# The order of the expert weight loads in a hybrid diffusion step: down weights behind their own block's gate and up weights

### What does this kernel compute?

```python
D_MODEL = 1024; N_EXPERTS = 64; TOP_K = 8; D_EXPERT = 256; ROUTED_SCALE = 2.5
# w_gate_e, w_up_e: (64, 1024, 256)    w_down_e: (64, 256, 1024)
def moe(h, w_router, b_router, w_gate_e, w_up_e, w_down_e, w_gate_s, w_up_s, w_down_s):
    ...
    gates = jnp.einsum('nk,nke->ne', wk, jax.nn.one_hot(idx, N_EXPERTS, dtype=jnp.float32)).astype(t.dtype)
    act = jax.nn.silu(jnp.einsum('nd,edf->nef', t, w_gate_e)) * jnp.einsum('nd,edf->nef', t, w_up_e) * gates[:, :, None]
    routed = jnp.einsum('nef,efd->nd', act, w_down_e)
    shared = (jax.nn.silu(t @ w_gate_s) * (t @ w_up_s)) @ w_down_s
    return (routed + shared).reshape(B, T, D)
```

### What was edited?

In the first group and in the loop over the others, the loads of `dn` for block u are issued right behind the loads of `gu` for block u. Before, they were issued behind the loads of `gu` for block u+1. The two loads of `dn` behind the loop go. No wait, no buffer and no engine other than SyncE is changed.

```diff
-            late = []
             for u in range(FIXED, BPG):
                 now = [(x, expert_at(slice(x, x + 1))) for x in turns[True][u]]
                 for x, e in now:
                     load_gu(x, None, e)
-                for x, e in late:
+                for x, e in now:
                     load_dn(x, None, e)
-                late = now
             sp.wait_ge(S["passes_ready"], 2)
             with sp.Fori(1, passes * NGRP) as b:
-                late = [(x, expert_at(bass.ds(b * EPG + (x - EPG), 1))) for x in turns[False][-1]]
                 for u in range(BPG):
                     now = [(x, expert_at(bass.ds(b * EPG + x, 1))) for x in turns[False][u]]
                     for x, e in now:
                         load_gu(x, b, e)
-                    for x, e in late:
-                        load_dn(x, b - 1 if u == 0 else b, e)
-                    late = now
-            for x in turns[False][-1]:
-                load_dn(x, passes * NGRP - 1, expert_at(bass.ds(passes * NE + (x - EPG), 1)))
+                    for x, e in now:
+                        load_dn(x, b, e)
```

### What does the profiler show before the change?

The page is one execution under the profiler, slowest core; times in us unless marked ns, Lnnn a source line. Parts: engine busy times, 40 slices in busy tenths (PEclk is TensorE's granted clock), DMA queues, the critical chain, the costliest instruction groups (busy, mean ns, idle before and its releaser), DMA issues.

```text
span 1070.7 us, 12051 instructions
## 1 busy us (share of the span) xinstructions
PE 894.3 (84%) x4264; PEld 536.3 (50%) x4264; DVE 348.4 (33%) x835; ACT 258.6 (24%) x423; POOL 161.0 (15%) x212
## 2 busy tenths in 40 slices
PE   4799899999899895898868878878878989878860
PEld 2478686888898894443323323333333334333320
DVE  1634553666465667111111111111111111111105
ACT  2456424433333331111111011111111111111111
POOL 6200000000000412021011111111011011112112
PEclk9799899999999987999889899889989989989985
DMA  9965776222233415989999999999999999989914
GB/s 347 349 219 192 251 259 156 70 68 69 79 118 125 182 68 207 412 285 386 393 403 392 375 390 379 374 391 363 359 381 353 366 354 389 388 351 396 338 33 180
DMA packets 90474, 299.57 MB, mean 280 GB/s; under 512 B 18372, under 2 KB 40960, under 8 KB 65600
## 3 DMA queue, kind: packets, MB, share of 16 engines
q1 hardware_dynamic: 67600, 263.21, 62.7%
q0 software_dynamic: 14128, 31.27, 10.9%
q10 hardware_dynamic: 8704, 4.54, 1.7%
HBM read 287.16 MB, written 29.63 MB: 296 GB/s over the span
## 4 chain that ended last, share of the span: by engine, by line
PE 53%; DMA 34%; DVE 6%; ACT 2%; issue 2%; POOL 1%; SPq 1%; ACTq 1%; POOLq 0%; DVEq 0%
DMA gu<-in_w_up_e_dram 30%; PE bank L1296 18%; PE bank L962 7%; PE bank L964 7%; PE bank L963 7%; PE bank L1316 4%; PE bank L990 2%; DMA xg<-h_dram,slot_tok 2%; PE bank L1125 1%; PE bank L1031 1%; PE bank L1283 1%; DMA chunk_raw<-in_w_ada_dram 1%; DMA y_dram<-y_sb,slot_row 1%; PE bank L1057 1%; PE bank L1103 1%
## 5 line engine op out<-in xcount | busy, mean ns | idle before, releaser
L1296 PE MATMUL bank<-gu,x_t 128*64 128x512 f32 (+1 forms) x1024 | 322.0, 677 | 87.6 <-DMA gu<-in_w_up_e_dram 86.5
L1296 PEld LDWEIGHTS bank<-gu,x_t 128*64 128x64 f32 (+1 forms) x1024 | 114.3, 168 | 263.7 <-issue 243.9
L1316 PE MATMUL bank<-dn,a_t 128*64 128x512 f32 (+1 forms) x512 | 145.8, 598 | 1.2 <-ACT y_sb L927 1.2
L647 POOL DMA_INDIRECT y_dram<-y_sb,slot_row x40 | 64.0, 1600 | 488.2 <-issue 337.4
L1712 DVE TENSOR_TENSOR act_sb<-silu_sb,bank 128x256 f32<-128x256 f32 x40 | 16.8, 421 | 367.4 <-ACT silu_sb L936 367.4
L936 ACT ACTIVATE silu_sb<-bank 128x256 f32<-128x256 f32 x40 | 15.4, 385 | 369.8 <-PE bank L1296 369.8
L962 PE MATMUL bank<-h_hi,chunk_lo 128*128 128x384 f32 x272 | 96.0, 353 | 0.0
L964 PE MATMUL bank<-h_hi,chunk_hi 128*128 128x384 f32 x272 | 92.4, 340 | 0.0
L963 PE MATMUL bank<-h_lo,chunk_hi 128*128 128x384 f32 x272 | 92.1, 339 | 0.0
L1316 PEld LDWEIGHTS bank<-dn,a_t 128*64 128x64 f32 (+1 forms) x512 | 48.9, 151 | 69.6 <-issue 68.2
L927 ACT ACTIVATE y_sb<-bank,slot_gate 128x512 f32<-128x512 f32 x80 | 50.6, 684 | 124.4 <-PE bank L1316 110.8
(11 more groups left out here) (319 smaller groups left out, 1035.8 us busy)
## 6 DMA issues: line engine op xcount, KB each, us to landing
gu<-in_w_gate_e_dram SPq DMA_DIRECT2D x64, 1024.0 KB, 10.7
gu<-in_w_up_e_dram SPq DMA_DIRECT2D x64, 1024.0 KB, 22.4
dn<-in_w_down_e_dram SPq DMA_DIRECT2D x64, 1024.0 KB, 22.5
chunk_raw<-in_w_ada_dram SPq DMA_DIRECT2D x24, 1024.0 KB, 8.8
chunk_raw<-in_w_in_dram SPq DMA_DIRECT2D x18, 1024.0 KB, 5.4
chunk_raw<-in_w_out_dram SPq DMA_DIRECT2D x4, 1024.0 KB, 4.9
chunk_raw<-in_w_pa_dram SPq DMA_DIRECT2D x2, 1024.0 KB, 5.0
chunk_raw<-in_w_pb_dram SPq DMA_DIRECT2D x2, 1024.0 KB, 5.1
```

The source lines that it names most:

```text
L647: pool.indirect_dma_start(y_dram[:, :], bass.IndirectOffsetOnAxis(ap=slot_row[:, u % UN:u % UN + 1], axis=0), y_sb[u % 2][:, :], None, bou ...
L1296: mm = pe.matmul(bank[2 + u % 2][at_x, :].rearrange("p (g n) -> p g n", g=2), x_t[:, cols], wide[:, :, k, :], start=(k == 0), stop=(k == K ...
L1316: mm = pe.matmul(bank[5 + half][at_x, :], a_t[:, cols], dn[x % RING][:, wc], start=(k == 0), stop=(k == 1))
```

### What were the times without the change?

| | |
|---|---|
| time, median of 3 runs | 1068.91 us (1066.82 to 1069.91) |
| the profiled execution's own time, and its span | 1072.45 us, 1070.7 us |
| PE busy | 894.3 us, 84% of the span |
| queue q1 (all weight loads) | 263.21 MB, 62.7% |
| queue q0 (gathers and scatters of 40 blocks, and some stores) | 31.27 MB, 10.9% |
| chain that ended last | PE 53%, DMA 34%, of it `gu<-in_w_up_e_dram` 30% |
| gate and up matmuls, L1296 | 322.0 us busy, 87.6 us idle before them, 86.5 of it released by the DMA of `gu` |
| down matmuls, L1316 | 145.8 us busy, 1.2 us idle before them, none of it released by a DMA |
| `chunk_raw<-in_w_in_dram`, 1 MB, issue to landing | 5.4 us, median |
| `gu<-in_w_up_e_dram`, 1 MB, issue to landing | 22.4 us, median |

### What happened to the run time?

The kernel now needs 2.6% more time.

The changed kernel takes 1097.78 us (median; 1096.62 to 1098.94), the kernel before 1069.41 us: a ratio of 1.0262, 95% interval 1.0245 to 1.0278. That is 28 us slower, and above the upper bound of the range.

A forecast was written before the change was run, and what follows sets the result against it. Transfers were taken to bound the expert blocks. Six gaps (+20 us), the last block (+2.6 us) and the first group (about -4 us) summed to +19 us, 1088 us, shaded to 1084 us; range 1070 to 1094 us.

The forecast's parts named there:

- the range: Whole kernel: 1070 to 1094 us, around an expected 1084 us.
- the transfers bound the blocks: Expert blocks: DMA engines busy 0.96 of the time, TensorE waiting only for gate and up weights; earlier down weights save nothing.
- a gap opens at the second L of each LLH: Three looped groups: transfers run dry for about 3.4 us at six places, +20 us.
- The sum: All terms over the whole kernel: +19 us, giving 1088 us before shading to 1084 us.
- the first group gains 4 us: First group: two down loads move into a hole where the engines ran short (275 GB/s), about -4 us.
- gathers would fill part of the gaps: At the gaps: gathers may partly fill them, so 1088 us was shaded to 1084 us.
- there are six such places: Three looped groups: six second L blocks of LLH with a gap of about 3.4 us each, +20 us.
- the last block's weights arrive one down load later: Last block: its gate and up weights land one down load later, +2.6 us.
- The other side: Down-slot waits open no gap and only the first group's hole is filled: about 1065 us; chance of faster 0.13.

### Why the prediction of the direction was right, and that of the size was not

The main cause of the 28 us: SyncE issues in the order of its program, and the wait for a down slot, which ends only with the down matmuls, was put ahead of the loads of the next block's gate and up weights. Where two L blocks (two experts of 64 token slots each) are followed by an H block (one expert), too little has been issued before that wait, and the transfers, which bound these blocks, run dry (DMA share 0.09 for 5 us in one such place). With that wait removed by a fifth down slot at the six such places inside the loop, and every transfer in the changed order, the kernel took 1077.6 us instead of 1097.8 (ratios to the kernel before 1.0064 and 1.0262). With the queue waiting for the down slots as in the changed kernel, but every transfer in the old order, it took 1.0044 times the kernel before. It needs both: 0.6% and 0.4% apart, 2.6% together.

**That the transfers bound the blocks and down weights never made TensorE wait: right.** The idle time before down matmuls is 1.2 us in both profiles, none of it released by a DMA, so loading them earlier could not gain there.

**That a gap opens at the second L of each LLH in the loop, worth 3.4 us, six times: right in the place and the mechanism, and near in the price, but partly by luck.** From the first of these places to the last, five periods of five blocks grew by 17.7 us, 3.5 us each. The gap itself was larger than forecast. The sum had taken 12.5 us of issued transfers against a wait of 13.4 us, and 2.5 us for a start from empty. In the changed kernel the down matmuls ended 13.1 to 14.4 us after the block's start, but until then the engines were busy for 7.7 to 11.6 us (mean 9.3 us, from the trace), since part of what was issued had already landed; starting again cost about 1.5 us. Together they were idle for 5.9 us a place. The price stayed at 3.5 us because the engines had been idle for about 2 us a period elsewhere in the kernel before (as with a share of 0.47 from 803 to 808 us), and that went: over the five periods their idle time grew from about 10 to 28 us, as much as the time. The sum had no term for either, and the two errors nearly cancel. In the trace of the changed kernel SyncE issued nothing for 18.6 us around such a place. The Trainium skill, page "DMA: Bandwidth & Descriptors", section "Anatomy of one DMA — SWDGE (gpsimd) path", says that the DMA engines do not wait on semaphores, and that a wait happens on the issuing sequencer ahead of dispatch. By that rule, a load behind the wait is unknown to the engines until the wait ends; the trace agrees for these loads from SyncE, with the rate at 38 GB/s until SyncE went on.

**That the first group gains 4 us, as two down loads move up into a hole: wrong.** With the new order in the first group alone, its last block left out, the ratio was 1.0000 (0.9982 to 1.0017), which leaves no room for 4 us. The loads did move up: the rate from 450 to 460 us rose from 335 to 417 GB/s. But the hole moved too: for 480 to 490 us it fell from 351 to 282 GB/s, as the next gate and up loads now stood behind the down slot that block 3 frees (issued from 488.90 us on, before from 483.34 us). The step looked at what moves in and not at what the same wait holds back.

**That gathers would fill part of the gaps, the reason for shading 1088 us to 1084 us: wrong.** In the gap the rate fell to 38 GB/s, gathers included, and a period grew by the full 3.5 us. This shading and the 4 us of the first group are 8 us of the 14 us between 1084 and 1098 us. Without them the sum would have given 1092 us.

**That there are six such places: a seventh dry stretch was not counted, but its price is not shown.** The last two L blocks of the first group and the first H block of the loop make it, across the boundary of two pieces of code (DMA share 0.67 and 0.62 for 5 us each). With the down loads of the H blocks behind two L blocks put back, the ratio was 1.0072; with that of each group's first H block put back as well, it was 1.0037, about 3.7 us less. By the traces only 0.5 us of this had been gained when TensorE reached the first of the six places in the loop, and 3.0 us came over the five periods behind it.

**That the last block's weights arrive one down load later, 2.6 us: not seen, and not ruled out.** In both runs with down loads put back, the last block's gate and up loads come as before the change, and 0.72% and 0.37% (about 4 us) remained. So a later arrival at the end cannot be what remains there. With the fifth slot the later arrival stays, and the ratio was 1.0064; a difference of 2.6 us (0.24%) would be hidden in the intervals. What the traces show is that the changed kernel was already 6.3 us behind at the start of the first of the six places (613.86 us against 607.52), and lost only 0.3 us more from the last of these starts to the end of the span. The two down loads that now stand ahead of that first second L's weights, about 5 us of transfer, would fit; no run separates this, and where the last 4 us go stays open. Shorter dips at other down slots (share 0.60 for 5 us with the fifth slot, where 0.9 us a period remained) have a part in the 0.6%.

**The other side, a time of 1065 us because no gap opens, was ruled out** by the dry stretches. TensorE's clock is no rival cause: TensorE's busy time rose by 4.3 us in all (894.3 to 898.6 us), and slower matmuls cannot have added more. Before the L block at 776.84 us it had waited 6.22 us, and the granted clock was 0.50 (1.2 GHz of 2.4) for 776 to 781 us. So part of the slower matmuls follows from the longer waits; how much was not separated.

### What carries over to other kernels?

In a queue that issues in order, a load that is moved forward takes its buffer's wait with it: ask which event frees the buffer, and what stands behind the wait. At each block compare what is issued ahead of that wait and has not landed yet, in us of transfer, with the time until the event; the places where the first is smaller lose most, and they must be looked for across loop and group boundaries too. A load that fills a hole can open another, when its wait holds back what came next. If the order is wanted for other reasons, one more buffer at the tight place (8 KB a partition here) buys back most of it.

### What did the runs show of the hardware that was not expected?

Each 1 MB load raises its semaphore 16 times. The times of these 16 landings behind the first of them, in us, the median over the down loads issued after 600 us, from the traces (45 and 43 loads):

```
before    0.0 0.1 0.2 0.2 0.3 0.5 1.0 1.6 2.7 3.8 4.5 4.8 6.3 6.4 11.7 13.9
changed   0.0 0.1 0.2 0.5 0.6 0.8 1.1 1.3 1.4 1.7 2.1 2.9 3.5 3.7  4.1  4.3
```

In the kernel before, two of the sixteen shares of a load arrived 11.7 and 13.9 us after the first, though 1 MB takes about 2.6 us at the 415 GB/s of a full queue. The last one came 8 to 18 us after the first in every one of the 45 loads, and a wait for the weights ends with the last of them. In the changed kernel the spread is 4.3 us, and behind a dry stretch it is under 1 us (0.2 to 0.7 us for the load that SyncE issues as the wait ends, in five of the six places). Read together: with a queue that hardly ever empties some shares fall behind and stay behind, and a dry stretch lets them catch up. So a mean DMA share near 1 hides which shares are late, and a second L block's weights complete when much of what was issued behind them has landed already, which fits the 9.3 us of transfers that were left at such a place where the sum had 12.5. That this is the reason was not tested by a run of its own. The Trainium skill, page "DMA: Bandwidth & Descriptors", section "Latency and other measured facts", says that engines 7 and 15 are usually slower than the others; two late shares of sixteen would fit it, but the trace does not tell which engine a landing came from.
